# A decoder layer with cross attention and routed experts: the last seven tiles of residual rows stay in SBUF

**Profile.** One profiled execution on the slowest core, in us unless ns is written; L12 is line 12 of the kernel. 1 busy time (PEld: TensorE's weight loads), 2 busy tenths in 40 slices (PEclk: granted clock), 3 DMA queues, 4 the chain that ended last, 5 costly groups with the idle time before them and its releaser, 6 DMA issues.

```text
span 2380.9 us, 45123 instructions; the slowest of 8 cores (2345.8 to 2380.9 us)
## 1 busy us (share of the span) xinstructions
PE 1715.3 (72%) x12113; PEld 981.9 (41%) x12113; DVE 1133.7 (48%) x3162; ACT 1160.2 (49%) x2739; POOL 912.7 (38%) x969
## 2 busy tenths in 40 slices
PE   0278777887758999999968999998187788783000
PEld 0144444444435555565625666665043343341000
DVE  3567778787753322111135677776233222223334
ACT  1256666666645667777815555554043443341000
POOL 2456677676620000000003354543534443443332
PEclk9699999999979999999989999999588998887555
DMA  9765555555269545333254597764698767778999
GB/s 215 218 126 114 105 114 113 111 119 106 69 187 233 155 127 125 88 87 85 48 130 112 134 163 166 168 158 124 180 325 283 249 212 248 281 277 267 324 329 323
DMA packets 138000, 416.59 MB, mean 175 GB/s; under 512 B 26647, under 2 KB 51863, under 8 KB 132128
## 3 DMA queue, kind: packets, MB, share of 16 engines
q0 software_dynamic: 57152, 189.87, 35.6%
q1 hardware_dynamic: 71392, 190.29, 24.5%
q10 hardware_dynamic: 9216, 33.56, 3.6%
HBM read 447.16 MB, written 185.60 MB: 266 GB/s over the span
## 4 chain that ended last, share of the span: by engine, by line
PE 45%; DMA 16%; issue 10%; DVE 9%; ACT 7%; another core or an unknown queue 5%; POOL 4%; SPq 1%; POOLq 1%; ACTq 1%; DVEq 1%; PEldq 0%
DMA s_y<-ys_s,s_pos 7%; PE bank L1194 5%; PE bank L1974 5%; PE bank L1565 5%; PE bank L1219 4%; DMA s_xrow<-xs_s,s_xidx 4%; PE bank L631 4%; PE bank L1180 4%; PE bank L1181 4%; PE bank L1529 3%; PE bank L1581 3%; PE bank L1989 2%; DMA tab_s<-s_tb_m 1%; ACT s_o_n L801 1%
## 5 line engine op out<-in xcount | busy, mean ns | idle before, releaser
L1231 ACT ACTIVATE s_PTt<-bank,s_rsk 128x512 bf16<-128x512 f32 (+1 forms) x576 | 354.3, 652 | 156.9 <-DVE s_x2t L1280 79.9
L631 PE MATMUL bank<-s_w_all,s_xT 128*128 128x512 bf16 (+1 forms) x1280 | 299.0, 388 | 74.1 <-DVE s_rpB L822 31.2
L1974 PE MATMUL bank<-s_wall,s_XsT 128*128 128x512 bf16 x768 | 219.5, 438 | 52.7 <-ACT s_XsT L2000 52.7
L1194 PE MATMUL bank<-s_Vaug,s_PTt 128*128 128x129 bf16 x2112 | 220.4, 221 | 26.7 <-ACT s_PTt L1231 26.2
L1180 PE MATMUL bank<-s_QT,s_KTn 128*128 128x512 bf16 (+1 forms) x576 | 209.4, 364 | 20.1 <-DVE s_KTr L1054 20.1
L1194 PEld LDWEIGHTS bank<-s_Vaug,s_PTt 128*128 128x128 bf16 x2112 | 162.3, 98 | 147.2 <-issue 42.1
L631 PEld LDWEIGHTS bank<-s_w_all,s_xT 128*128 128x128 bf16 x1280 | 122.9, 100 | 238.6 <-issue 123.3
L2070 DVE TENSOR_TENSOR s_hid<-bank,s_sa 128x256 bf16<-128x256 f32 x96 | 40.7, 424 | 328.3 <-ACT s_sa L2005 309.7
L1913 POOL DMA_INDIRECT s_wall<-ewb_all,s_widx x96 | 95.8, 998 | 247.5 <-PE bank L1989 151.6
L2000 ACT COPY s_XsT<-bank 128x1024 bf16<-128x1024 bf16 x96 | 98.0, 1021 | 173.9 <-remote 121.0
L1974 PEld LDWEIGHTS bank<-s_wall,s_XsT 128*128 128x128 bf16 x768 | 78.5, 108 | 146.9 <-issue 95.3
(11 more groups left out here) (342 smaller groups left out, 3916.0 us busy)
## 6 DMA issues: line engine op xcount, KB each, us to landing
ys_s<-s_yt SPq DMA_DIRECT2D x96, 512.0 KB
s_xt<-x SPq DMA_DIRECT2D x32, 512.0 KB, 4.0
ewb_all<-ew_g POOLq DMA_DIRECT2D x32, 512.0 KB
ewb_all<-ew_u POOLq DMA_DIRECT2D x32, 512.0 KB
ewb_all<-ew_d POOLq DMA_DIRECT2D x32, 512.0 KB
s_x2t<-x SPq DMA_DIRECT2D x32, 512.0 KB, 5.5
x_s<-s_x2t ACTq DMA_DIRECT2D x32, 512.0 KB
s_x3t<-x_s SPq DMA_DIRECT2D x32, 512.0 KB
```

What stands on the lines that cost most here:

```text
L631: mm = pe.matmul(B[key][:, 0:n], lhsT=xT[b][:, c, :], rhs=w_all[:, c, a:a + n], start=(c == 0), stop=(c == 7))
L1194: mm = pe.matmul(B[key][:, 0:129], lhsT=pt[:, (s - r0) * 128:(s - r0 + 1) * 128], rhs=Vaug[:, j, h, :], start=(j == 0), stop=(j == 4 * i + s))
L1231: act.activation(out=PTt[m % 4][:, 0:n], in_=B[key][:, 0:n], func=AF.Exp, scale=rsk[:, j, h:h + 1]).then_inc(*B.empties(key))
L1974: mm = pe.matmul(B[key][:].rearrange("p (g f) -> p g f", g=2), lhsT=XsT[n % 3][:, c, :], rhs=wgu[:, c, :, :], start=(c == 0), stop=(c == 7))
```

**Timings so far.**

| | before |
|---|---|
| time, median of 3 runs | 2375.8 us (2374.48 to 2400.98) |
| the profiled execution: its time / span of its slowest core (core 1) | 2382.72 us / 2380.9 us |
| spans of the eight cores | 2345.8 to 2380.9 us |
| TensorE / VectorE / ScalarE / GpSimd busy | 72% / 48% / 49% / 38% |
| bytes moved by DMA of this core | 416.59 MB, 175 GB/s on average |
| loads `s_xo<-out` and stores `out<-s_xo` in phase 6 and ahead of it | 32 of 512 KB each, 10.4 and 9.4 us from issue to landing |
| gathers `s_y<-ys_s,s_pos` | 64 |

**Task.**

```python
h = rms_norm(x, attn_norm_g)                       # x: (8, 4096, 1024) float32
c_q, c_kv, k_pe, rq, rk, rv, rg = split(h @ w_in)
x = x + concat(mla_group(...), retention_group(...)) @ w_out
hc, m = rms_norm(x, cross_norm_g), rms_norm(mem, mem_norm_g)   # mem: 256 rows
x = x + memory_cross_attention(hc, m, ...)         # 4 heads of 256
hm = rms_norm(x, moe_norm_g)
x = x + hierarchical_moe(hm, ...)                  # 1 of 4 groups, 2 of its 8 experts per row, FF 256
```

**Modification.** The seven `x1t` buffers move from phase 3 to the allocation that lives to the kernel's end. Phase 3 no longer stores tiles 25 to 31 to `out_d`. Phase 6 takes tiles 25 to 31 first, adding to them in `x1t`, and then tiles 0 to 24, adding to them in `xo` as before. The ten `hm_b` buffers become halves of five buffers `hmx`, and four of these are also the `xo` buffers.

```diff
--- before.py
+++ after.py
@@ -1316,8 +1316,10 @@
         ge, ex = sb("ge", [128, NT, 4], F32, p36), sb("ex", [128, NT, 8], F32, p36)
         shift = sb("shift", [128, 32], F32, p36)
         b_rt = sb("b_rt", [128, 36], F32, p36)
-        NH, NX5 = 10, 8
-        hm_b = [sb("hm_b%d" % i, [128, 1024], BF16, p36) for i in range(NH)]
+        NH, NX5, KEPT = 10, 8, 7
+        x1t = [sb("x3t%d" % i, [128, 1024], F32, p36) for i in range(KEPT)]
+        hmx = [sb("hmx%d" % i, [128, 2, 1024], BF16, p36) for i in range(NH // 2)]
+        hm_b = [hmx[i // 2][:, i % 2, :] for i in range(NH)]
         xrow = [sb("xrow%d" % i, [128, 1024], BF16, p36) for i in range(NX5)]
         xz, iot, d_hm = keep.new("rows_zero"), keep.new("iota"), keep.soft("hm_out", NH)
 
@@ -1433,11 +1435,11 @@
                         return sb(name, shape, dt, stack)
                     return [sb("%s%d" % (name, i), shape, dt, stack) for i in range(n)]
 
-                NX, NS = 7, 6
+                NX, NS = KEPT, 6
                 Vp = p3("Vp", [128, 8, 1024], BF16)
                 mg, mg_t = p3("mg", [128, 1024]), p3("mg_t", [128, 8])
                 w_rt0, w_rt = p3("w_rt0", [128, 8, 36]), p3("w_rt", [128, 8, 36])
-                x1t, xb, hcT = p3("x3t", [128, 1024], F32, NX), p3("x3b", [128, 1024], BF16, 2), p3("hcT", [128, 8, 128], BF16, 2)
+                xb, hcT = p3("x3b", [128, 1024], BF16, 2), p3("hcT", [128, 8, 128], BF16, 2)
                 junkA, junkQ = p3("junk3a", [128, 1024], BF16), p3("junk3q", [128, 1024], BF16)
                 qc_b, qcT = p3("qc_b", [128, 1024], BF16, 2), p3("qcT", [128, 4, 2, 128], BF16, 2)
                 Pf, Pn, PTn = p3("Pf", [128, 4, 256]), p3("Pn", [128, 4, 256], BF16, 2), p3("PTn", [128, 8, 128], BF16, 2)
@@ -1492,8 +1494,9 @@
                                 sp.dma_start(out=t_[:], in_=src).then_inc(*w_ld.up(16))
                         if alive(r - 2):
                             t = r - 2
-                            sp.wait_ge(*B.empty(("o1", t)))
-                            sp.dma_start(out=out_d[rows(t), :], in_=x1t[t % NX][:]).then_inc(*d_x2[t % NX].up(16))
+                            if t < NT - KEPT:
+                                sp.wait_ge(*B.empty(("o1", t)))
+                                sp.dma_start(out=out_d[rows(t), :], in_=x1t[t % NX][:]).then_inc(*d_x2[t % NX].up(16))
                     for s in d_x2:
                         sp.wait_ge(*s.all())
 
@@ -1783,7 +1786,7 @@
                             dve.wait_ge(*rs2_(t + 1))
                             if t >= NH:
                                 dve.wait_ge(*d_hm[t % NH](32 * (t // NH)))
-                            dve.scalar_tensor_tensor(out=hm_b[t % NH][:], in0=x1t[t % NX][:], scalar=sm3[t % NS][:, 21:22], in1=mg[:], op0=ALU.mult,
+                            dve.scalar_tensor_tensor(out=hm_b[t % NH], in0=x1t[t % NX][:], scalar=sm3[t % NS][:, 21:22], in1=mg[:], op0=ALU.mult,
                                                      op1=ALU.mult).then_inc(*hmb.up())
                         if alive(r - 2):
                             x2_add(r - 2, 0)
@@ -1866,7 +1869,7 @@
                             pool.wait_ge(*hmb(t + 1))
                             for k in range(2):
                                 pool.indirect_dma_start(out=xs_d[:, :], out_offset=bass.IndirectOffsetOnAxis(ap=posx[:, k, t:t + 1], axis=0),
-                                                        in_=hm_b[t % NH][:].bitcast(I32), in_offset=None, bounds_check=reg_xs, oob_is_err=False).then_inc(*d_hm[t % NH].up(16))
+                                                        in_=hm_b[t % NH].bitcast(I32), in_offset=None, bounds_check=reg_xs, oob_is_err=False).then_inc(*d_hm[t % NH].up(16))
 
                 p3_sp()
                 p3_act()
@@ -1946,7 +1949,7 @@
                             sp.wait_ge(*B.empty(("y1", n)))
                             sp.dma_start(out=ys_d[i * 128:(i + 1) * 128, :], in_=yt[n % 5][:]).then_inc(*d_y[n % 5].up(16))
                     for t in range(4):
-                        sp.dma_start(out=xo[t][:], in_=out_d[rows(t), :]).then_inc(*d_xo[t].up(16))
+                        sp.dma_start(out=xo[t], in_=out_d[rows(t), :]).then_inc(*d_xo[t].up(16))
                     for s in d_y:
                         sp.wait_ge(*s.all())
 
@@ -2095,41 +2098,46 @@
 
             with ExitStack() as ps:
                 y1, y2 = ([sb("%s_%d" % (n, i), [128, 1024], F32, ps) for i in range(4)] for n in ("y1", "y2"))
-                d_y1, d_y2, d_out, sm = sigs.soft("y1_in", 4), sigs.soft("y2_in", 4), sigs.new("out", 4), sigs.new("summed")
+                d_y1, d_y2, d_out, d_kept, sm = sigs.soft("y1_in", 4), sigs.soft("y2_in", 4), sigs.new("out", 4), sigs.new("out_kept"), sigs.new("summed")
+
+                order = list(range(NT - KEPT, NT)) + list(range(NT - KEPT))
+
+                def base(n):
+                    t = order[n]
+                    return x1t[t % KEPT][:] if n < KEPT else xo[t % 4]
 
                 def p6_pool():
                     reg_npos = pool.to_reg(NPOS - 1)
-                    for t in range(NT):
-                        b = t % 4
-                        if t >= 4:
-                            pool.wait_ge(*sm(2 * (t - 3)))
+                    for n, t in enumerate(order):
+                        b = n % 4
+                        if n >= 4:
+                            pool.wait_ge(*sm(2 * (n - 3)))
                         for k, (yy, dy) in enumerate(((y1, d_y1), (y2, d_y2))):
                             pool.indirect_dma_start(out=yy[b][:], out_offset=None, in_=ys_d[:, :],
                                                     in_offset=bass.IndirectOffsetOnAxis(ap=pos12[:, k, t:t + 1], axis=0),
                                                     bounds_check=reg_npos, oob_is_err=False).then_inc(*dy[b].up(16))
 
                 def p6_sp():
-                    for t in range(4, NT):
-                        b = t % 4
-                        sp.wait_ge(*d_out[b](16 * (t // 4)))
-                        sp.dma_start(out=xo[b][:], in_=out_d[rows(t), :]).then_inc(*d_xo[b].up(16))
+                    for t in range(4, NT - KEPT):
+                        sp.wait_ge(*d_out[t % 4](16 * (t // 4)))
+                        sp.dma_start(out=xo[t % 4], in_=out_d[rows(t), :]).then_inc(*d_xo[t % 4].up(16))
 
                 def p6_dve():
-                    for t in range(NT):
-                        b = t % 4
-                        dve.wait_ge(*d_xo[b](16 * (t // 4 + 1)))
-                        dve.wait_ge(*d_y1[b](16 * (t // 4 + 1)))
-                        dve.scalar_tensor_tensor(out=xo[b][:], in0=y1[b][:], scalar=w12[:, 0, t:t + 1], in1=xo[b][:], op0=ALU.mult, op1=ALU.add).then_inc(*sm.up())
-                        dve.wait_ge(*sm(2 * t + 1))
-                        dve.wait_ge(*d_y2[b](16 * (t // 4 + 1)))
-                        dve.scalar_tensor_tensor(out=xo[b][:], in0=y2[b][:], scalar=w12[:, 1, t:t + 1], in1=xo[b][:], op0=ALU.mult, op1=ALU.add).then_inc(*sm.up())
+                    for n, t in enumerate(order):
+                        b = n % 4
+                        if n >= KEPT:
+                            dve.wait_ge(*d_xo[t % 4](16 * (t // 4 + 1)))
+                        dve.wait_ge(*d_y1[b](16 * (n // 4 + 1)))
+                        dve.scalar_tensor_tensor(out=base(n), in0=y1[b][:], scalar=w12[:, 0, t:t + 1], in1=base(n), op0=ALU.mult, op1=ALU.add).then_inc(*sm.up())
+                        dve.wait_ge(*sm(2 * n + 1))
+                        dve.wait_ge(*d_y2[b](16 * (n // 4 + 1)))
+                        dve.scalar_tensor_tensor(out=base(n), in0=y2[b][:], scalar=w12[:, 1, t:t + 1], in1=base(n), op0=ALU.mult, op1=ALU.add).then_inc(*sm.up())
 
                 def p6_act():
-                    for t in range(NT):
-                        b = t % 4
-                        act.wait_ge(*sm(2 * t + 2))
-                        act.dma_start(out=out_d[rows(t), :], in_=xo[b][:]).then_inc(*d_out[b].up(16))
-                    for s in d_out:
+                    for n, t in enumerate(order):
+                        act.wait_ge(*sm(2 * n + 2))
+                        act.dma_start(out=out_d[rows(t), :], in_=base(n)).then_inc(*(d_kept if n < KEPT else d_out[t % 4]).up(16))
+                    for s in d_out + [d_kept]:
                         act.wait_ge(*s.all())
 
                 p6_pool()
@@ -2140,7 +2148,7 @@
 
         phase3()
         cws.close()
-        xo += [sb("xo_%d" % i, [128, 1024], F32, p36) for i in range(4)]
+        xo += [hmx[i][:].rearrange("p a n -> p (a n)").bitcast(F32) for i in range(4)]
         phase5()
         phase6()
         p36.close()
```

**Estimate beforehand.** It took DMA, 99% busy at 325 GB/s after the last expert tile, as the bound. Seven removed loads were to give 10.5 us and the seven stores nothing, so 2365 us, with a range of 2357 to 2375 us.

**After the run.** New time over old: 0.9945, so faster.

The changed kernel took 2361.13 us (median of 18 runs, 2352.16 to 2508.02) against 2373.58 us (18 runs, 2363.29 to 2523.36) for the kernel before. The ratio is 0.9945, with a 95% interval of 0.9928 to 0.9962, that is 13.1 us less (9.0 to 17.1).

The account below looks back on a forecast made before the run.

Parts of the forecast that it names:

- DMA bounds the last phase: After the last expert tile: DMA engines 99% busy at 325 GB/s, so seven removed loads, 3.67 MB, save their bytes' time.
- the gain is 10.5 us: Whole kernel: seven loads removed from the last phase save 10.5 us, the removed stores nothing, giving 2365 us.
- the two ways: Last phase, pricing seven loads: 3.67 MB at 325 GB/s is 11.3 us; their queue's 2.83 us per MB is 10.4 us.
- the second round of four tiles comes down: Last phase, third estimate: second round falls from 24.9 to the last round's 16.7 us, 8 us, plus part of the third.
- the seven stores are worth nothing: Cross attention: seven removed 0.5 MB stores lie off the path, DMA engines 57% busy there, so they give nothing.
- The strongest way to slower: Last phase: latency of four gather pairs keeps rounds near 22 us; moved buffers cost the experts' phase microseconds; about 2380 us.

**Why the prediction was right.**

The measured cause: the last phase, from the last expert matmul to the end, takes as long as the DMA engines need for its bytes (some 314 GB/s over the phase, the engines 99% busy in its middle), and the change takes 3.67 MB of loads out of it. The last phase went from 217.0 to 205.8 us, 11.2 us, in the median of the eight cores, against 13.1 us (9.0 to 17.1) for the whole kernel.

- That DMA bounds the last phase and a load there is worth its bytes: right, and shown from both sides. With seven loads of the same size put back that nobody waits for, the last phase took 218.1 us and the kernel 0.9993 (0.9953 to 1.0032) of the time before. With the seven waits put back on loads of 8 KB the last phase took 206.2 us.
- That the gain is 10.5 us, taken between 10.4 us (the share of time of the queue that carries the loads, 1.49 us a load) and 11.3 us (3.67 MB at 325 GB/s, 1.61 us a load): right. The stretch gave 11.2 us. In a second set of runs, made together, the last phase took 218.1 us with all 32 loads' bytes, 207.8 us with seven loads fewer and 176.1 us with 28 fewer, which is 1.47 us a load for the seven and 1.50 us for all. One profiled execution of each kernel can't choose between the two ways, but over the 28 loads the queue's own share comes nearer. The remaining 1.9 us up to the 13.1 us of the ratio lie within its interval, and no stretch shows them reliably.
- That the second round of four tiles comes down from 24.9 to 16.7 us of gather wait, and the third partly, 8 us and some more: this held for the rounds and failed as a way to the sum. Core 1's first three gather waits were 16.66, 24.87 and 23.63 us and are 15.47, 17.36 and 22.58 us, 9.8 us less. But its five later ones took 6.1 us more (104.18 to 110.29 us), which the forecast left as they were, so that core 1's whole phase fell by 4.2 us only (214.5 to 210.3). Core 5's fell by 11.3 us and core 2's by 14.6 us; core 5's first three rounds took 6.6 us less, and its last one 3.9 us less, where the forecast expected nothing. The waits of single rounds move among themselves; the whole phase, over all cores, gives the sum.
- That the seven stores are worth nothing: right as far as these runs resolve it. With them put back the kernel took 0.9951 (0.9919 to 0.9983) of the time before, against 0.9945 (0.9928 to 0.9962) without them, and the cross attention phase did not grow (447.8 us with, 450.6 us without). The DMA engines are busy 52 to 56% of the time at its end with the stores in. A cost of a few microseconds would hide in the interval.
- The strongest way to slower, that four gather pairs in flight hold the rounds near 22 us by their latency and the moved buffers disturb the experts' phase: the first half is refuted, for with 28 of the 32 loads gone every round of core 5 waits 15 to 19 us. The second doesn't show: the expert tiles took 431.6 us against 425.4 us in the median, within a spread of over 30 us among cores, and 427.2 to 430.1 us in the four other kernels with the buffers in their new places. With the buffers there and the loads' bytes back the total was that of the kernel before.

The Trainium skill, in HBM Reference, Specifications (TRN2), gives about 358 GB/s for a core when both cores of a memory domain stream. Here, with all eight cores at work, core 5 moved 307 to 314 GB/s over the last phase and 307 to 321 GB/s in its middle with the engines 99% busy or more, below that figure; the runs do not show whether memory or the engines' handling of the rows sets it.

**What to carry to other kernels.**

Where the DMA engines are 99% busy, price a removed transfer by its bytes over the rate of that very stretch, or better by the engine time per MB of its own queue, and expect nearly all of it back (1.4 to 1.6 us for a load of 0.52 MB here). Where they are half idle, the same transfer may cost nothing that can be measured. Don't price it by the waits that the chain names: in a stretch full of DMA the chain names whichever transfer happened to land last, and a wait put back without its bytes cost nothing here. Count bytes per stretch to see what is left: after this change 25 of 32 tiles still go out and come back, and with none of the other 21 loads in the last phase that phase took 176 us.

**What the runs showed of the hardware.**

- In the stretch with the engines 99% busy a load of 8 KB (128 rows of 64 bytes) took 9.1 us from issue to landing, a load of 512 KB 10.3 us on the same core (medians of 7 and 25), while a 512 KB store with the engines 52 to 56% busy landed in 3.9 us. In the busy stretch the latency hardly depends on the transfer's own bytes, which points to the traffic ahead of it; that it is this traffic was not tested.
- Bytes of different queues cost different time: with no loads but the first four in the last phase, the gathers took 3.48 us of the 16 engines' time per MB and the plain stores 2.44 us, and the mean rate was 307 GB/s instead of 314.
- The expert tiles' stretch spread by 32 to 35 us between the cores of one execution before and after the change, more than twice what the change gives, so a change of half a per cent is seen in the stretch it touches, on all cores, long before it is seen in the slowest core's span.
